# Expert pairs 1 to 7: tokens fetched by indirect transfers, memory products in later pairs, nine more landing places for weights

**Profiler page.** One profiled execution on the slowest core, in us unless ns is written; L12 is line 12 of the kernel. 1 busy time (PEld: TensorE's weight loads), 2 busy tenths in 40 slices (PEclk: granted clock), 3 DMA queues, 4 the chain that ended last, 5 costly groups with the idle time before them and its releaser, 6 DMA issues.

```text
span 3175.8 us, 39278 instructions
## 1 busy us (share of the span) xinstructions
PE 3095.4 (97%) x15592; PEld 2120.9 (67%) x15592; DVE 1462.4 (46%) x2840; ACT 690.5 (22%) x1417; POOL 364.8 (11%) x316
## 2 busy tenths in 40 slices
PE   8999999999999999999999999999989999999998
PEld 2445785444433586866866888857768487588887
DVE  2254653211113656636625554445575564355443
ACT  2041221000002416324121000033371321300000
POOL 4400030000000353110000000001231101100000
PEclk9999999999999999999999999999999999999999
DMA  8241247999997121121222222222202112122221
GB/s 334 103 166 41 80 163 298 407 408 405 410 409 293 54 87 54 47 86 41 86 72 75 80 93 86 102 73 74 93 8 93 60 61 99 54 79 94 80 94 39
DMA packets 120438, 435.27 MB, mean 137 GB/s; under 512 B 13376, under 2 KB 15168, under 8 KB 119616
## 3 DMA queue, kind: packets, MB, share of 16 engines
q1 hardware_dynamic: 114768, 417.91, 34.9%
q10 hardware_dynamic: 5488, 14.84, 1.2%
HBM read 428.50 MB, written 4.19 MB: 136 GB/s over the span
## 4 chain that ended last, share of the span: by engine, by line
PE 91%; DVE 4%; ACT 2%; issue 1%; DMA 1%; DVEq 1%; POOL 0%; ACTq 0%; SPq 0%
PE bank L746 89%; PE bank L1493 1%; ACT arena L1943 1%; DMA ring<-in_stream 1%; DVE arena L2935 1%; DMA h<-in_stream 1%; DVEq L2931 0%; ACT arena L1953 0%; ACT arena L1994 0%; PE bank L1488 0%; DVE arena L2933 0%; PE bank L1438 0%; DVE arena L2518 0%; DVE arena L2963 0%; DVE arena L2475 0%
## 5 line engine op out<-in xcount | busy, mean ns | idle before, releaser
L746 PE MATMUL bank<-arena 128*128 128x256 f32 (+12 forms) x5632 | 947.3, 368 | 35.9 <-ACT arena L1943 17.3
L746 PEld LDWEIGHTS bank<-arena 128*128 128x128 f32 (+4 forms) x5632 | 652.9, 172 | 280.4 <-issue 144.3
L746 PE MATMUL bank<-arena,ring 128*128 128x256 f32 (+2 forms) x1952 | 516.6, 419 | 3.2 <-DVE y L2386 1.8
L746 PE MATMUL bank<-h,ring 128*128 128x256 f32 (+2 forms) x1776 | 512.1, 445 | 1.6 <-issue 1.3
L746 PEld LDWEIGHTS bank<-arena,ring 128*128 128x128 f32 (+1 forms) x1952 | 346.6, 186 | 152.5 <-issue 107.9
L746 PEld LDWEIGHTS bank<-h,ring 128*128 128x128 f32 (+1 forms) x1776 | 325.6, 187 | 149.3 <-issue 113.0
L2227 POOL TENSOR_TENSOR sq<-sq 128x512 f32<-128x512 f32 (+1 forms) x67 | 88.8, 1325 | 1768.9 <-ACT sq L1707 1768.9
L746 PE MATMUL bank<-ring,arena 128*64 128x512 f32 (+2 forms) x1116 | 254.8, 602 | 14.4 <-ACT arena L1726 12.2
L746 PE MATMUL bank<-y,arena 128*128 128x256 f32 (+1 forms) x1100 | 247.3, 381 | 0.0
L746 PEld LDWEIGHTS bank<-y,arena 128*128 128x128 f32 x1100 | 208.5, 190 | 31.1 <-issue 3.0
L746 PE MATMUL bank<-y,ring 128*128 128x256 f32 (+1 forms) x752 | 216.6, 442 | 0.0
(11 more groups left out here) (350 smaller groups left out, 2840.6 us busy)
## 6 DMA issues: line engine op xcount, KB each, us to landing
ring<-in_stream SPq DMA_DIRECT2D x617, 512.0 KB, 5.0
arena<-in_stream SPq DMA_DIRECT2D x108, 512.0 KB, 11.8
h<-in_stream SPq DMA_DIRECT2D x37, 512.0 KB, 10.9
sig<-in_stream SPq DMA_DIRECT2D x17, 512.0 KB, 11.7
sq<-in_stream SPq DMA_DIRECT2D x17, 512.0 KB, 10.9
x<-in_xT ACTq DMA_DIRECT2D x1, 2048.0 KB, 11.8
arena<-memory_kv ACTq DMA_DIRECT2D x4, 512.0 KB, 6.4
outT<-h ACTq DMA_DIRECT2D x8, 256.0 KB, 2.1
```

The lines of the kernel that those rows point to most:

```text
L746: ins = pe.matmul(out, lhsT, rhs, start=start, stop=stop, skip_group_check=loose)
```

**Starting point.**

| | before |
|---|---|
| median of three runs | 3177.62 us (3177.58 to 3179.21) |
| the profiled execution | 3177.64 us |
| its span in the profile | 3175.8 us |
| TensorE busy | 3095.4 us (97%) |
| VectorE, ScalarE, GpSimd busy | 1462.4, 690.5, 364.8 us |
| moved by DMA | 435.27 MB |
| shares of the chain that ended last | TensorE 91%, VectorE 4%, ScalarE 2%, DMA 1% |

**Reference program.**

```python
def ec_moe(h, w_router, w_gate_e, w_up_e, w_down_e):
    l = h.shape[1]
    cap = EC_CAPACITY * l // N_EXPERTS
    aff = jax.nn.softmax((h @ w_router).astype(jnp.float32), axis=-1)
    top_aff, top_idx = lax.top_k(jnp.swapaxes(aff, 1, 2), cap)

    def per_set(hs, idx, wgt):
        xs = hs[idx]
        a = jax.nn.silu(jnp.einsum('ecd,edf->ecf', xs, w_gate_e)) * jnp.einsum('ecd,edf->ecf', xs, w_up_e)
        y = jnp.einsum('ecf,efd->ecd', a, w_down_e) * wgt[..., None].astype(hs.dtype)
        return jnp.zeros_like(hs).at[idx.reshape(-1)].add(y.reshape(-1, hs.shape[-1]))

    return jax.vmap(per_set)(h, top_idx, top_aff)
```

**Modification.**

- Tokens of pairs 1 to 7. The token-major input of the experts (`h2k`, 512 x 1024, 2 MB) is written to device memory before the experts. In pair 0, 28 small products give the token number of every place of pairs 1 to 7. GpSimd then fetches the 128 rows of 4 KB of each pair by an indirect transfer into the first quarter of `h2k`, and TensorE turns them by 8 transposes. Pair 0 is still picked by products.
- The memory products move from pairs 0 to 4 to pairs 2 to 6. For this the memory (1 MB) is loaded into `hmb` twice, in pair 0 for layer 0 and in pair 2 for layer 1; before, it was loaded there once, ahead of the experts.
- Places: one more of the arena (23 that are used again and again), and 11 instead of 3 that are filled once ahead of the experts: 34 instead of 25 slots.

```diff
-MEM_PAIRS = (0, 1, 2, 3, 4)
+MEM_PAIRS = (2, 3, 4, 5, 6)
 SLOTS_MEM = 4 + 2 * (len(MEM_PAIRS) - 1)
 EXPERT = [entry for pair in range(E // 2) for step in range(6)
-          for entry in ([("memory", pair, i) for i in range(2 if pair else 4)] if step == 2 and pair in MEM_PAIRS else [])
+          for entry in ([("memory", MEM_PAIRS.index(pair), i) for i in range(2 if pair > MEM_PAIRS[0] else 4)]
+                        if step == 2 and pair in MEM_PAIRS else [])
...
-MORE = 6
+MORE = 7
 LENT = 4
 WIDE = RING + MORE + LENT
-SPARE = 3
+LENT_H, LENT_SIG, LENT_SQ = [WIDE - 4, WIDE - 3], WIDE - 2, WIDE - 1
+ONCE_OUT, ONCE_KEYS, ONCE_H = [WIDE + i for i in range(7)], [WIDE + 7, WIDE + 8], [WIDE + 9, WIDE + 10]
 
 
 def ring_places():
 
     first = [(SLOTS_ONE + i) % RING for i in range(RING)]
-    wide = list(range(RING, RING + MORE)) + first + list(range(RING + MORE, WIDE))
-    once = wide[:MORE] + [WIDE] + wide[MORE:MORE + RING] + [WIDE + 1, WIDE + 2] + wide[MORE + RING:]
+    wide = list(range(RING + 1, RING + MORE)) + [RING] + first[:8] + [LENT_SIG, LENT_SQ] + first[8:] + LENT_H
+    once = (wide[:MORE - 1] + ONCE_OUT + wide[MORE - 1:WIDE - 2] + ONCE_KEYS + LENT_H + ONCE_H)
+    assert len(once) == WIDE + len(ONCE_OUT + ONCE_KEYS + ONCE_H)
...
+    put(ce, CSE, "token", np.arange(T).reshape(TT, P).T)
...
+        token = carve(E // 2).bitcast(I32)
+        xs_tok = h2k[:, 0, :]
...
-        lent = [a.rearrange("p b t -> p (b t)") for a in (h[:, 4:6, :], h[:, 6:8, :], sig[:, :, :], sq[:, :, :],
-                                                          y[:, 4:6, :], h[:, 0:2, :], h[:, 2:4, :])]
+        lent = [a.rearrange("p b t -> p (b t)") for a in (h[:, 4:6, :], h[:, 6:8, :], sig[:, :, :], sq[:, :, :])]
+        lent += [y[:, 4:6, :].rearrange("p b t -> p (b t)"), acts]
+        lent += [y[:, 2 * i:2 * i + 2, :].rearrange("p b t -> p (b t)") for i in (0, 1, 3)]
+        lent += [xsT[:, 1, :, :].rearrange("p k c -> p (k c)"), aT.rearrange("p k c -> p (k c)")]
+        lent += [yexp[:, 0, :], yexp[:, 1, :]]
+        lent += [h[:, 2 * i:2 * i + 2, :].rearrange("p b t -> p (b t)") for i in range(2)]
...
-                elif PLACE[s] == WIDE:
+                elif PLACE[s] in ONCE_OUT or PLACE[s] in (RING, LENT_SIG):
                     sp.wait_ge(oprod_made, 28)
+                elif PLACE[s] == LENT_SQ:
+                    sp.wait_ge(ms_made, NORMS["rms_2"][0] + 1)
+                elif PLACE[s] in ONCE_KEYS:
+                    sp.wait_ge(kv_made, 4)
                 elif PLACE[s] >= RING + MORE:
                     sp.wait_ge(h2k_made, 2 * TT)
                 elif s >= RING:
                     sp.wait_ge(mpart_taken, 44)
-                sp.dma_start(slot_tile(PLACE[s]), stream[s]).then_inc(landed[PLACE[s]], 16)
+                sp.dma_start(slot_tile(PLACE[s]), stream[s]).then_inc(landed[landing_of(PLACE[s])], 16)
...
             def gather(pair, halves=(0, 1)):
                 for half in halves:
-                    if pair:
+                    if pair == 0:
+                        pe.wait_ge(sel_ready, 1)
+                        for k in range(4):
+                            for m in range(TT):
+                                ins = mm(bank[:, half, P * k:P * k + P], h2k[:, m, 512 * half + P * k:512 * half + P * k + P],
+                                         selx[:, m, 0:2, :].rearrange("p e c -> p (e c)"),
+                                         m == 0, m == TT - 1, loose=True)
+                    else:
                         pe.wait_ge(silu_made, 2 * pair - 1 + half)
-                    if half == 0:
-                        pe.wait_ge(sel_ready, 1 if pair == 0 else 1 + TT)
-                    for k in range(4):
-                        for m in range(TT):
-                            ins = mm(bank[:, half, P * k:P * k + P], h2k[:, m, 512 * half + P * k:512 * half + P * k + P],
-                                     selx[:, m, 2 * pair:2 * pair + 2, :].rearrange("p e c -> p (e c)"),
-                                     m == 0, m == TT - 1, loose=True)
+                        pe.wait_ge(xs_landed, 16 * pair)
+                        for k in range(4):
+                            ins = pe.transpose(bank[:, half, P * k:P * k + P],
+                                               xs_tok[:, 512 * half + P * k:512 * half + P * k + P], c_("ident"))
                     ins.then_inc(xs_made, 1)
+
+            def token_numbers():
+
+                b = begin(n1("token"))
+                pe.wait_ge(sel_ready, 1 + TT)
+                for pair in range(1, E // 2):
+                    for m in range(TT):
+                        ins = mm(b[:, pair:pair + 1], selx[:, m, 2 * pair:2 * pair + 2, :].rearrange("p e c -> p (e c)"),
+                                 ce_("token")[:, m:m + 1], m == 0, m == TT - 1, loose=True, free=False)
+                ins.then_inc(made1, 1)
 
             def choose(pair):
...
-                        ins = mm(bank[:, 6 + m, :], mem0[:, k, P * m:P * m + P], ws, k == 0, k == KD - 1, free=False)
+                        ins = mm(bank[:, 6 + m, :], hmb[:, k, P * m:P * m + P], ws, k == 0, k == KD - 1, free=False)
...
+                if pair == 0:
+                    token_numbers()
...
-            act.wait_ge(oprod_made, 28)
-            act.dma_start(posi, pos_d).then_inc(loaded_late, 16)
-            act.dma_start(hmb, memT_d).then_inc(loaded_late, 16)
...
+            act.drain()
+            act.dma_start(tokens_d.rearrange("(m p) n -> p m n", m=TT), h2k).then_inc(kv_stored, 16)
             take_xs(0)
-            act.wait_ge(kv_stored, 16)
+            act.wait_ge(kv_stored, 32)
...
+                    act.dma_start(hmb, memT_d).then_inc(loaded_late, 16)
...
+                    if pair == 0 and half == 1:
+                        act.dma_start(posi, pos_d).then_inc(loaded_late, 16)
+                        act.dma_start(hmb, memT_d).then_inc(loaded_late, 16)
...
+                    pool.wait_ge(taken1, ONE["token"] + 1)
+                    pool.wait_ge(kv_stored, 32)
                     for pair in range(E // 2):
                         if pair >= 2:
                             pool.wait_ge(selw_in, pair - 1)
@@ -2239,6 +2286,11 @@
                                            selx[:, :, 2 * pair:2 * pair + 2, :],
                                            aff[:, 2, :, 2 * pair:2 * pair + 2].rearrange("p m (e c) -> p m e c", c=1)
                                            .to_broadcast([P, TT, 2, CAP]), ALU.mult).then_inc(shared, 1)
+                        if pair < E // 2 - 1:
+                            pool.wait_ge(xs_made, 2 * pair + 2)
+                            pool.indirect_dma_start(xs_tok, None, tokens_d,
+                                                    bass.IndirectOffsetOnAxis(token[:, pair + 1:pair + 2], 0)
+                                                    ).then_inc(xs_landed, 16)
...
+                if pair == 1:
                     dve.wait_ge(loaded_late, 32)
-                    norm(lambda k: hmb[:, k, :], lambda k: hmb[:, k, :], lambda k: p1("gmem1", k), 1, KD, MEM, inc=hmb_made)
+                    norm(lambda k: hmb[:, k, :], lambda k: hmb[:, k, :], lambda k: p1("gmem0", k), 1, KD, MEM, inc=hmb_made)
+                    dve.tensor_copy(posf, posi)
+                    dr()
+                if pair in (1, 2):
+                    angles(pair - 1)
...
+                if pair == MEM_PAIRS[0]:
+                    dve.wait_ge(loaded_late, 48)
+                    norm(lambda k: hmb[:, k, :], lambda k: hmb[:, k, :], lambda k: p1("gmem1", k), 1, KD, MEM, inc=hmb_made)
```

More of the change, by code:

```diff
@@ L91, with landing_of @@
 PLACE, BEFORE, LANDINGS = ring_places()
+for s_ in range(SLOTS):
+    if PLACE[s_] >= WIDE:
+        LANDINGS[s_] = len(ONCE_OUT) if PLACE[s_] in ONCE_OUT else len(ONCE_KEYS + ONCE_H)
+def landing_of(place):
+    return place if place < WIDE else WIDE if place in ONCE_OUT else WIDE + 1
 def numbered(stages):
@@ L109 @@
     ("s6", 2), ("s7", 2), ("g3", 1), ("pm7", 2),
-    ("logits", 1), ("affT", 1), ("slotT", 1)])
+    ("logits", 1), ("affT", 1), ("slotT", 1), ("token", 1)])
 SCORE_BANK = [5 + (ONE["pm7"] + i) % 3 for i in range(2)]
@@ L119 @@
 ONE_FIXED[ONE["logits"]] = 6
+ONE_FIXED[ONE["token"]] = 7
 ROUTER_BANK = 7
@@ L201 @@
 CS1, N_CS1 = columns([("maskf", P), ("maskb", P), ("scan", 768)])
-CSE, N_CSE = columns([("iota", CAP)])
+CSE, N_CSE = columns([("iota", CAP), ("token", TT)])
 PR1, N_PR1 = columns([("ada_b", 48), ("g1", 8), ("g2", 8), ("b_decay", 4), ("gn", 1), ("pool_scale", 4),
@@ L470, in ce_ @@
             return cse[:, o:o + w]
-        landed = [sem(f"landed{i}") for i in range(WIDE + SPARE)]
+        landed = [sem(f"landed{i}") for i in range(WIDE + 2)]
         slot_read = sem("slot_read")
@@ L485, in two_blocks @@
         xg_made = sem("xg_made")
-        x_rooted, router_made = sem("x_rooted"), sem("router_made")
+        x_rooted, xs_landed = sem("x_rooted"), sem("xs_landed")
         gain_made = sem("gain_made")
```

(54 more changed lines are left out.)

**Effect.** New time over old: 1.0025, so close to no change.

The changed kernel takes 3185.41 us (median of 10 runs, 3184.08 to 3186.57), the kernel before 3177.31 us beside it. The ratio is 1.0025, 95% interval 1.0015 to 1.0034: a quarter of a per cent slower, 8.1 us.

The account below looks back on a forecast made before the run. The prediction took transfers to end the experts' stage: +16.7 us for added bytes, -19 for idle time filled, +9.5 for idle time left, about +7 us, giving 3185 us, range 3174 to 3198 us.

Parts of the forecast that it names:

- Transfers set the end of the stage: End of the experts: the last expert slot lands at 993.54 us and TensorE takes it at once, so transfers end the stage.
- TensorE's relief: Experts, pairs 1 to 7: TensorE gains over 30 us from dropped selection products, but waits for weights instead.
- The single prices: TensorE in the experts: 56 transposes take some 13 us, 28 token-number products 5 to 7, replacing 53.0 us.
- the two limits: Through the experts: TensorE is busy all the time, and from 540 us the weight stream is saturated too, at 409 GB/s late.
- The bytes: Ahead of the last expert slot: 2.1 MB token writes, 3.7 gathered rows, 1.05 second memory load; 6.8 MB, 16.7 us.
- The idle time: Transfers before and early in the experts: some 19 us idle to fill, 9 to 10 us left idle in pair 0.
- its 12 and 6 us: Idle transfer time that can be filled: about 12 us in 470 to 500 us and 6 us in 500 to 540.
- The places: Ahead of the experts: nine more slots (4.7 MB, 11.5 us) help fill idle transfer time, along with the token write.
- The way to the other side: Pair 0: token write and moved memory load fill the gap, stage ends 2 to 3 us earlier, 3175 us; faster-by-over-0.2% chance 0.16.

**Why the prediction was right, and what in it was off.**

**The main cause.** The kernel forecast at 3185 us took 3185.41, against 3177.31 before. The experts' stage ends when its last slot of weights (512 KB) lands, and the change put more on the transfers than it freed for them: 6.8 MB more ahead of that landing cost 16.7 us at the 409 GB/s of the saturated stream, and only 8.8 us of idle transfer time were won by the trace. The last slot landed 8.0 us later (1001.53 instead of 993.54 us), and the rest of the program took as long as before (2182.6 and 2182.3 us). Two interventions on the changed kernel bear this out. With the seven gathers left out (3.67 MB, 9.0 us by their bytes) it took 3175.96 us, 9.5 less. With the 28 products for the token numbers left out, which move no byte but stop the reissue of weights for 8 us in pair 0, it took 3174.05 us, 11.4 less.

**Transfers set the end of the stage: right, and so was TensorE's relief without effect.** The forecast read this from the chain, which ran through the last slot's landing. TensorE's work fell by 36 us (53.0 us of selection products gave way to 8.8 us of transposes and 8.1 us of token numbers), and came back as waiting: near the end of the stage a slot that TensorE waited for took 1.27 to 1.30 us in place of 0.90. The single prices were a little off, and nothing rested on them: the forecast had some 13 us for the transposes, at two records each, and 5 to 7 for the token numbers. It said that the two limits lie close together, but not how close: with selection by products put back and the new places kept, TensorE did not wait for weights, ended the stage at 993.11 us (994.68 before), and the kernel took 3177.10 us, the time of before. The kernel before had both limits within 2 us of each other. So easing the transfers alone brought nothing, and with TensorE eased the time followed what was put on the transfers; TensorE eased alone was not run.

**The bytes: right.** The forecast counted 6.8 MB from the sizes in the diff; by the profile's page 442.04 MB were moved in place of 435.27. That the gathers would cost their bytes and no more was assumed; without the gathers the kernel was 9.5 us faster, and their bytes make 9.0. The Trainium skill gives, in "DMA: Bandwidth & Descriptors", section "Where 436 GB/s comes from", 435 GB/s as the ceiling of the 16 ports, and some 358 GB/s as what binds transfers between device memory and the on-chip buffer. This case's saturated stretches show 409 to 410 with the DMA share at 1.03, below the first and above the second, so the measured rate was the price.

**The idle time: right in the sum, in part by luck, both parts off.** The forecast had about 19 us of idle time to fill and 9 to 10 us of it left in pair 0, 9.5 us won. Counted over 440 us to the last landing the change won 8.8: 11.2 ahead of the experts and 2.3 in the long stretch, less 4.7 in pair 0, where the idle time grew from 8.3 to 13.0 us and so stood above the 9 to 10 forecast. Over 470 to 540 us alone, the stretch that the forecast read, the rows give 21.8 us idle before at 409 GB/s, not 19 (its 12 and 6 us fit the idle rest of the DMA share, but that share reads 1.03 and not 1.00 in a saturated stretch), and 13.2 us after. Both terms were some 3 us too small, and in the difference that hardly shows. The term that was too small by the kernel's doing is the hole, the idle stretch of the transfers just behind the start of the experts. The token products take 8.1 us, not 5 to 7, and the slots behind them are read at half clock until 519.4 us. The clock stood at 0.50 from about 512.5 to 519.4 us, so it took half of that, some 3.4 us; at full clock the products would have come to 6.2 us (4.4 at full and half of the 3.65 at 0.50; worked out, not run). That it fell here was not foreseen. Without these products the idle time behind the start was 3.7 us, so they account for 9.3 of its 13.0.

**The places.** They were credited with up to 11.5 us for nine. With eight of them taken away (10.3 us of bytes) bytes worth 8.1 us fewer came ahead of the start, the hole was 2.8 us shorter, and the kernel took 3189.31 us, 3.9 more by the medians. So they pay, at less than half the credit: some of the last slots land after the start anyway, and places that are filled once stand in a block that reissues nothing while it is read (the hole is larger with them).

**The way to the other side** was that the token write and the moved memory load flow into the hole, at 3175 us. They did not: between the start and 530 us only one gather (0.52 MB) moved beside the weights, and the memory load came behind 530 us. Without the token products the kernel reached that time by another road, because the hole hardly opened: 3.7 us idle behind the start in place of 13.0, and 3174.05 us.

**What to carry to other kernels.**

Before engine work is turned into transfers, see which of the two ends the stage, and how far behind the other one is: TensorE busy and DMA share at 1.0 in the same stretch means that neither has room, and the chain at the end of the stage says which one is last. Then keep two accounts of the transfers up to the last landing, bytes at the saturated rate and idle time: bytes added early are free where they fill idle time, and in this kernel a stop of 8 us in the reissue of buffers, early in a stage of 500 us, cost 9 to 11 us at its end. Two guesses, read from the hole and not tried: spread places that are filled once among those that are refilled, and let no pause of the consumer fall on a block of them.

**What the runs showed of the hardware.**

- **A clock that falls under a busy engine.** TensorE worked on 56 records of 128x128 weights with one streamed column each, and both the products and the weight loads were recorded busy for 1.00 of every microsecond; still the granted clock went from 1.00 to 0.50 (2.4 to 1.2 GHz) some 4.4 us after they began, and came back at about 519.4 us, 3.2 us after full-width products had begun again. With the gathers left out it fell in the same products, at about 508.1 us, and came back only at 518.3 us, 5.4 us after full-width products had begun again; with eight fewer places it was at 0.50 from 508.8 to 515.6 us. With these products left out it stayed at 1.00 from 500 us to the end of the experts. The Trainium skill says in "TensorE: Matmul & The Clock Gate", section "Part 1: The HAM clock gate (the "warmup" mystery)", that the gate follows how busy the array has been; the traces agree with its two levels, and show the clock fall in a stretch that the records call busy throughout.
- **In the saturated stream one issue takes longer.** In the changed kernel landing times rose to 15.6 to 15.9 us, the time of some 12 slots of 1.28 us, though there were 23 places to load into; the issue of one transfer then took SyncE 1.08 us, where most issues of the kernel before took 0.33. What limits the transfers under way to a dozen is not shown.
- **The start of the experts wanders.** They began at 499.50 us before and at 501.10 after, and at 497.24 to 499.46 in the four other runs, with the granted clock between 0.73 and 0.95 in 490 to 500 us. Each is one profiled execution; 1.6 of the 8.0 us between the two profiles stand ahead of the experts by this, and whether the change or chance put them there was not tried. What follows the last slot's landing took 2182.3 us before and 2182.6 after, and 2183.9, 2184.3 and 2184.1 with the token products, the gathers and eight places left out; so a difference of 2 us between two single profiles says little.
